# Prompt attention stores channel-row halves, and the merge stage adds and scales them

## The chip, the cores and the metric

The kernel runs on one core of a Trainium2 chip. The metric is device microseconds of one execution, the median of several; lower is better. Engines are named as in the profile: PE (TensorE), DVE (VectorE), ACT (ScalarE), POOL (GpSimd) and SP (SyncE, which here only issues DMAs).

## The reference

One step of a hybrid decoder layer: a prompt of 2048 tokens and 8 sequences of 8 new tokens. What the change touches is branch B on the prompt (8 heads, 64 value channels, 128 query rows per tile) and the merge of both branches:

```python
s = jnp.where(kpos[None, :] <= qpos[:, None], s, -jnp.inf)
p = jax.nn.softmax(s, axis=-1).astype(v.dtype)
return jnp.einsum('bhqk,bkhv->bqhv', p, v)
...
mla_o = mla_mixer(q_nope, q_pe, c_kv, k_pe, w_uk, w_uv) * jax.nn.silu(g_m)
p_mla = mla_o @ w_br_mla
merged = jax.nn.sigmoid(mg_r) * p_ret + jax.nn.sigmoid(mg_m) * p_mla
y = x + merged @ w_out
```

Everything is float32. The kernel splits each matmul operand into a high and a low part (`fp32r`), so a product is three matmuls (`three`, L66 to L68), and a value tile carries its high part in 64 channels and its low part in the next 64.

## The kernel before

The program runs stage after stage: `front` (norm, input projection, the small projections), `decode` (the paged attention of the new tokens), `attend` (prompt attention) and `merge` (gates, both branch projections, output projection, final norm). The change touches `attend` and `merge`.

`attend` runs 64 steps `g`, 8 for each head. A step handles query tiles i and 15-i (i = g mod 8), together always 17 key blocks of 128, in five groups `j` of at most four blocks (NGR = 5). Three steps overlap: scores of step g+1, transposes and first products of step g, last products of step g-1. Each engine's order is written by hand in its `step`:

- PE: `scores(j)` (three matmuls of a group into bank j), `turn(j)` (transposes of the probabilities into bank 5 or 6), `values(g, j)` (products with the value tile into bank 7), and `folded` (L1916), between `turn(1)` and `scores(3)`. Bank 7 is one: `values(g, 0)` waits until the result of step g-1 is out of it (semaphore `out`).
- ACT: first in a step the copy of one half of bank 7 into `ot` (L1773, `oc`), then `high(0)`, `high(1)` (L1754), the exponentials `exps` (L1767), and `high(2)` to `high(4)` between them.
- DVE: `peak(0)`, `peak(1)` (row maxima, L1812), `sums` (L1826 and L1829: row sums and their reciprocals), `join` (L1833: adds bank 7's other half to `ot`), `low(0)` (L1802), `peak(2)`, `result` (L1841: scales by the row factors into `out`), `low(1)`, `peak(3)` and so on. `turn(j)` needs `low(j-2)`, `values(g, j)` needs `low(j)`.
- SP: `load(r)` fetches K, Q and V of two heads, each head when the products of its predecessor in the buffer are done (4 MB a head, seven DMAs, L1715 to L1718), and `store(r-1)` (L1724) writes 1 MB for two heads to the DRAM tensor `OA` (token rows, 512 channels).

PE's `folded` multiplies `ot` (channels of high and low part on the partitions, queries on the free axis) by a stack of two 64 x 64 identities: it adds the two halves and turns queries onto the partitions.

`merge` runs 8 blocks of 256 tokens. A block multiplies 24 matmuls for each of 8 chunks `k` of channels (`br`), and then the output projection (`y`) for two token tiles. SP's `main(n+1)` (L2034 to L2040) fetches the operands of the next block when `br(n, 7)` is done. PE's `turn(n+1)` (L2176) sits between the output projections of the two tiles and transposes `oa` into banks 0 and 1. DVE's `gated(n+1)` (L2133, L2135) multiplies that by the gate `gm` and makes the low part; ACT's `gated` (L2097) makes the high part in between. Both stand after the first tile's final norm in their engines' order.

Of the kernel before, what the change touches and what calls it, by code (L numbers as in the profile page):

```python
# [1631 lines left out]
def attend(nc, T, early):  # L1632
# [7 lines left out]
    with ExitStack() as ctx:  # L1640
        sb, ps, sem = kit(nc, ctx)
        ident, hide, one_r = sb("t_ident", [P, P]), sb("t_hide", [P, P], F32R), sb("t_one_r", [P, P], F32R)
        hide_raw = sb("t_hide_raw", [P, P])
# [6 lines left out]
        total, den, rinv = sb("t_total", [P, 2, NGR]), sb("t_den", [P, 2, 2]), sb("t_rinv", [P, 2, 2])  # L1650
        ot = sb("t_ot", [P, 2, P])
        fold = sb("t_fold", [P, VD])
        out = sb("t_out", [P, 2, TILES, 2 * VD])
        w_raw = sb("t_w_raw", [P, 1, D_MODEL])
        bk = ps("t_bank", [P, 8, 512])
# [5 lines left out]
        by_group, by_tile, by_step = "qk mxs ex tp hi lo".split(), "red nm".split(), "dn rc pv oc jn of out".split()  # L1661
# [3 lines left out]
        consts, ready, stored = sem("t_consts"), sem("t_ready"), sem("t_stored")  # L1665
        w_in, w_high, w_low = sem("t_w_in"), sem("t_w_high"), sem("t_w_low")
        block = ctx.enter_context(nc.Block())
# [35 lines left out]
        @block.sync  # L1703
        def _(sp):
            for x in S:
                sp.sem_inc(S[x], CR[x])
            sp.dma_start(ident[:], T["ident"]).then_inc(consts, 16)
            sp.dma_start(hide_raw[:], T["hide"]).then_inc(consts, 16)

            def load(r):  # L1710
                for u in range(2):
                    step_done(sp, "pv", r, HS * (u + 1) - 1 - PAIR)
                    h = 2 * r + u
                    for x in range(2):
                        sp.dma_start(kt[u][x][0:NOPE].bitcast(F32), T["KT"][ds(h, 1), x].rearrange("a d t -> (a d) t")).then_inc(zin[u], 16)  # L1715
                        sp.dma_start(kt[u][x][NOPE:QD].bitcast(F32), T["PE"][x]).then_inc(zin[u], 16)
                        sp.dma_start(qt[u][x][:].bitcast(F32), T["QT"][ds(h, 1), x].rearrange("a d t -> (a d) t")).then_inc(zin[u], 16)
                    sp.dma_start(vt[u][:].bitcast(F32), T["VS"][:, ds(h, 1), :].rearrange("(t p) a c -> p t (a c)", p=P)).then_inc(zin[u], 16)  # L1718
# [7 lines left out]
            load(0)  # L1726
            for r in range(1, NH // 2):
                load(r)
                store(r - 1)
            store(NH // 2 - 1)  # L1730
            sp.wait_ge(stored, 16 * (NH // 2))

        @block.gpsimd
        def _(g):
            g.wait_ge(consts, 32)
            g.tensor_copy(hide[:], hide_raw[:]).then_inc(ready, 1)
            g.tensor_copy(one_r[:], ident[:]).then_inc(ready, 1)
            for i, (w, src, c) in enumerate(early):
                g.dma_start(w_raw[:], T[src][c * P:(c + 1) * P, :].rearrange("(a p) n -> p a n", p=P)).then_inc(w_in, 16)
                g.wait_ge(w_in, 16 * i + 16)  # L1740
# [3 lines left out]
                g.wait_ge(w_low, i + 1)  # L1744

        @block.scalar
        def _(a):
            def step(r, g, first, mid, last):
# [8 lines left out]
                def exps(e, k0=0, k1=NGR):  # L1757

                    lo, hi = of_tile(g + 1, e)
                    s = (g + 1) % 2  # L1760
                    tile_done(a, "nm", r, g + 1, e)
                    for j in range(lo + k0, min(hi, lo + k1)):
                        n = groups(g + 1)[j][4] * P
                        if e == 0:
                            group_done(a, "tp", r, g - 1, NGR - 1)
                            step_done(a, "rc", r, g - 1)
# [25 lines left out]
        def _(v):  # L1792
# [4 lines left out]
            def step(r, g, first, mid, last):  # L1797
# [50 lines left out]
                if mid:  # L1848
                    sums()
# [414 lines left out]
```

## Time and profile before

| | us |
|---|---|
| median of three runs | 2701.02 (2699.16 to 2702.49) |
| the profiled execution | 2702.32, of which 2700.5 from first to last instruction |
| PE busy | 2521.9 (93%) |
| DVE busy | 1472.5 (55%) |
| ACT busy | 1070.2 (40%) |
| `attend`, from the first scores to the last store's issue | some 1743.5 to 2272.4 |
| `merge`, from its first DMA to the end | 2279.6 to 2700.5 |

Times in the rows are microseconds from the first instruction. PEld rows are weight loads of PE and overlap PE. Matmul ends are modelled, so a sequence of PE rows is read from its starts. SPq rows are the DMA instructions that SP issues; "to landing" counts from the issue to the last byte's semaphore.

### The profile page before, as it was taken

How to read it: one execution, taken by the hardware profiler on the slowest of the kernel's cores; microseconds unless marked ns; L12 is line 12 of the kernel's file. 1: busy time of each engine (PE TensorE's matmuls, PEld its weight loads, DVE VectorE, ACT ScalarE, POOL GpSimd, SP SyncE). 2: the span in 40 equal slices, each digit the busy share in tenths (PEclk: the TensorE clock that was granted, in tenths of full speed). 3: DMA queues.
4: the chain of work that ended last, by engine and by line, in shares of the span. 5: the costliest groups of instructions: out<-in, count | busy, mean ns of one | idle time of the engine just before them, and what ended most of it. 6: DMA issues, size and time to landing. Idle time of an engine off the chain costs nothing. (4 is left out here: it accounts for less than half of the span.)

```text
span 2700.5 us, 43909 instructions
## 1 busy us (share of the span) xinstructions
PE 2521.9 (93%) x15725; PEld 2227.3 (82%) x15725; DVE 1472.5 (55%) x2836; ACT 1070.2 (40%) x2351; POOL 581.1 (22%) x446
## 2 busy tenths in 40 slices
PE   6999999999999999999789998399999996899998
PEld 6999987788878887788678887388888886799987
DVE  3345543355434544355358888188888885323232
ACT  3233431234313432233246665177777774211111
POOL 0014212124002320123115556130000000222322
PEclk9999999999999999999879999599999998999999
DMA  6678775778767876567444430523333302443431
GB/s 178 191 192 220 206 208 163 203 216 224 214 201 200 223 214 183 157 166 201 137 160 133 133 124 19 135 80 73 87 72 88 74 22 87 160 159 121 160 121 52
DMA packets 470442, 402.17 MB, mean 149 GB/s; under 512 B 50577, under 2 KB 419346, under 8 KB 463058
## 3 DMA queue, kind: packets, MB, share of 16 engines
q1 hardware_dynamic: 466690, 386.51, 50.5%
q10 hardware_dynamic: 2384, 8.65, 0.9%
q0 software_dynamic: 1152, 4.19, 0.5%
q8 instruction: 127, 2.08, 0.3%
q14 instruction: 89, 0.73, 0.1%
HBM read 297.82 MB, written 139.18 MB: 162 GB/s over the span
## 5 line engine op out<-in xcount | busy, mean ns | idle before, releaser
L66 PE MATMUL a_bank<-a_h_hi,a_w_hi 128*128 128x512 f32 (+3 forms) x1680 | 608.7, 362 | 20.2 <-DVE a_w_lo L755 15.1
L68 PE MATMUL a_bank<-a_h_hi,a_w_lo 128*128 128x512 f32 (+3 forms) x1680 | 596.5, 355 | 0.0
L67 PE MATMUL a_bank<-a_h_lo,a_w_hi 128*128 128x512 f32 (+3 forms) x1680 | 596.2, 355 | 0.0
L66 PEld LDWEIGHTS a_bank<-a_h_hi,a_w_hi 128*128 128x128 f32 (+1 forms) x1680 | 315.9, 188 | 67.6 <-DVE a_w_lo L755 18.7
L68 PEld LDWEIGHTS a_bank<-a_h_hi,a_w_lo 128*128 128x128 f32 (+1 forms) x1680 | 315.4, 188 | 44.2
L572 ACT ACTIVATE a_w_hi<-a_w_raw 128x1024 fp32r<-128x1024 f32 x168 | 175.0, 1043 | 437.1 <-PE a_bank L68 291.2
L67 PEld LDWEIGHTS a_bank<-a_h_lo,a_w_hi 128*128 128x128 f32 (+1 forms) x1680 | 316.2, 188 | 38.7
L755 DVE TENSOR_TENSOR a_w_lo<-a_w_raw,a_w_hi 128x1024 fp32r<-128x1024 f32 x168 | 204.6, 1218 | 203.9 <-ACT a_w_hi L572 203.9
L1754 ACT ACTIVATE t_pt<-t_bank 128x512 fp32r<-128x512 f32 (+3 forms) x320 | 171.2, 535 | 130.8 <-PE t_bank L1896 128.2
L1802 DVE TENSOR_TENSOR t_pt<-t_bank,t_pt 128x512 fp32r<-128x512 f32 (+3 forms) x320 | 194.5, 608 | 48.5 <-ACT t_pt L1754 45.0
L1812 DVE TENSOR_REDUCE t_mx<-t_bank 128x1 f32<-128x512 f32 (+3 forms) x320 | 192.1, 604 | 36.3 <-PE t_bank L1888 28.7
L1767 ACT ACTIVATE t_prob<-t_bank,t_nm 128x512 f32<-128x512 f32 (+3 forms) x320 | 196.7, 626 | 37.5 <-DVE t_nm L1819 36.4
L1907 PE MATMUL t_bank<-t_pt,t_vt 128*128 128x256 f32 x1088 | 190.1, 299 | 7.4 <-DVE t_pt L1802 6.3
L1309 POOL TENSOR_TENSOR p_nat<-p_lat,p_nat 128x1024 fp32r<-128x1024 f32 x64 | 152.3, 2379 | 153.1 <-DVE p_nat L1395 153.1
L768 DVE COPY a_zo<-a_bank 128x512 f32<-128x512 f32 (+2 forms) x90 | 53.7, 597 | 221.2 <-PE a_bank L68 221.1
L1896 PE MATMUL t_bank<-t_ident,t_prob 128*128 128x128 f32 x1088 | 172.4, 274 | 0.4 <-DVE t_pt L1802 0.4
L1907 PEld LDWEIGHTS t_bank<-t_pt,t_vt 128*128 128x128 f32 x1088 | 146.3, 189 | 28.0 <-DVE t_pt L1802 22.6
L66 PE MATMUL t_bank<-t_kt,t_qt 96*128 96x512 f32 (+3 forms) x320 | 133.1, 416 | 32.3 <-DMA t_vt<-between_VS 30.8
L1896 PEld LDWEIGHTS t_bank<-t_ident,t_prob 128*128 128x128 f32 x1088 | 129.4, 141 | 17.9 <-issue 0.9
L493 POOL TENSOR_TENSOR m_zs<-m_zs,m_sin 128x1024 f32<-128x1024 f32 (+1 forms) x17 | 39.5, 2324 | 411.4 <-DMA m_cs<-in_cs_pe 411.4
L67 PE MATMUL t_bank<-t_kt,t_qt 96*128 96x512 f32 (+3 forms) x320 | 118.4, 370 | 0.0
L68 PE MATMUL t_bank<-t_kt,t_qt 96*128 96x512 f32 (+3 forms) x320 | 118.2, 369 | 0.0
(323 smaller groups left out, 5278.1 us busy)
## 6 DMA issues: line engine op xcount, KB each, us to landing
a_w_raw<-in_w_in SPq DMA_DIRECT2D x164, 512.0 KB, 4.4
between_zT<-a_zo SPq DMA_DIRECT2D x164, 256.0 KB, 3.4
between_LAT<-in_lat_pool SPq DMA_DIRECT2D x256, 128.0 KB, 2.5
p_lat<-between_LAT SPq DMA_DIRECT2D x64, 512.0 KB, 3.2
y_mg<-between_zT SPq DMA_DIRECT2D x112, 128.0 KB, 2.5
t_qt<-between_QT SPq DMA_DIRECT2D x16, 768.0 KB, 12.5
a_x<-in_x_prompt SPq DMA_DIRECT2D x16, 512.0 KB, 5.3
m_zt<-between_zT SPq DMA_DIRECT2D x16, 512.0 KB, 4.7
```

The costliest lines, as they stand in the source:

```text
L66: pe.matmul(out, lh, rh, start=start, stop=False)
L67: pe.matmul(out, lh, rl, start=False, stop=False)
L68: return pe.matmul(out, ll, rh, start=False, stop=stop)
L572: a.activation(w_hi[:, i % 2, :, 0:m], w_raw[:, i % 2, :, 0:m], ACT.Copy).then_inc(w_his, 1)
L755: v.tensor_tensor(w_lo[:, i % 2, :, 0:m], w_raw[:, i % 2, :, 0:m], w_hi[:, i % 2, :, 0:m].bitcast(F32), ALU.subtract).then_inc(w_los, 1)
L1309: g.tensor_tensor(nat[t % 3][1][0:rows, 0:n], src, nat[t % 3][0][0:rows, 0:n].bitcast(F32), ALU.subtract).then_inc(S["nl"], 1)
L1754: a.activation(pt[:, c % 4, 0:n, 0], bk[:, 5 + c % 2, 0:n * P].rearrange("p (m q) -> p m q", q=P), ACT.Copy).then_inc(S["hi"], 1)
L1767: a.activation(prob[:, s, j, 0:n], bk[:, j, 0:n], ACT.Exp, bias=nm[:, s, e:e + 1], scale=SCALE, accum_out=total[:, s, j:j + 1]).then_inc(S ...
L1802: v.tensor_tensor(pt[:, c % 4, 0:n, 1], bk[:, 5 + c % 2, 0:n * P].rearrange("p (m q) -> p m q", q=P), pt[:, c % 4, 0:n, 0].bitcast(F32), A ...
L1812: v.tensor_reduce(mx[:, s, j:j + 1], bk[:, j, 0:n * P], AX.X, ALU.max).then_inc(S["mxs"], 1)
L1896: i = p.transpose(bk[:, 5 + c % 2, m * P:(m + 1) * P], prob[:, g % 2, j, m * P:(m + 1) * P], ident[:])
L1907: i = p.matmul(bk[:, 7, 2 * P * e:2 * P * (e + 1)], vt[u][:, k0 + m], pt[:, c % 4, m].rearrange("p x q -> p (x q)"), start=(k0 + m == 0), ...
```

## The change

In `attend`, `folded`, `sums` and `result` go. The accumulators of the exponentials keep all row sums of the whole stage in one tile (`total`, zeroed by POOL at the start). `join` moves to where `result` stood and is what now releases bank 7 (semaphore `ad`). Its 128 x 256 output goes to DRAM as it is, each step by a DMA of its own (128 KB, runs of 512 bytes, to the new tensor `OAP`). `ot` has two buffers; ACT's copy of step n waits for the landing of the store of step n-2. SP's order is rewritten: `load(r + 1, u)` comes ahead of `store(r, 7)` or `store(r, 15)`. At the end one DVE sum, one PE transpose and one DVE reciprocal make all the row factors at once, and a DMA writes them to `RINV`. POOL's weight loads keep their order.

In `merge`, PE's `turn` goes, with the load of the identity. `main` fetches the two halves (four DMAs of 256 KB onto 64 partitions each) and the row factors, broadcast over the channels (two of 256 KB), in place of `oa` (512 KB): nine DMAs a block for four. DVE's `gated` is three passes over 128 x 1024 for one, ahead of the low part.

```diff
-            def store(r):
-
-                step_done(sp, "out", r, PAIR - 1)
-                c = ds(2 * VD * r, 2 * VD)
-                sp.dma_start(T["OA"][:, c].rearrange("(t p) n -> p t n", p=P), out[:, r % 2]).then_inc(stored, 16)
-
...
+            def load(r, u):
+                step_done(sp, "pv", r, HS * (u + 1) - 1 - PAIR)
+                h = 2 * r + u
+                for x in range(2):
+                    sp.dma_start(kt[u][x][0:NOPE].bitcast(F32), T["KT"][h, x]).then_inc(zin[u], 16)
+                    sp.dma_start(kt[u][x][NOPE:QD].bitcast(F32), T["PE"][x]).then_inc(zin[u], 16)
+                    sp.dma_start(qt[u][x][:].bitcast(F32), T["QT"][h, x]).then_inc(zin[u], 16)
+                sp.dma_start(vt[u][:].bitcast(F32), T["VS"][:, ds(h, 1), :].rearrange("(t p) a c -> p t (a c)", p=P)).then_inc(zin[u], 16)
+
+            def store(r, g):
+                k, h, n = g % HS, 2 * r + g // HS, PAIR * r + g
+                step_done(sp, "ad", r, g)
+                to = T["OAP"][h].rearrange("p (t q) -> p t q", q=P)[:, k:TILES - k:TILES - 1 - 2 * k]
+                sp.dma_start(to, ot[:, n % 2]).then_inc(stored[n % 2], 16)
+
+            load(0, 0)
+            load(0, 1)
+            for r in range(NH // 2):
+                for g in range(PAIR):
+                    if g in (HS - 1, PAIR - 1) and r + 1 < NH // 2:
+                        load(r + 1, g // HS)
+                    store(r, g)
+            sp.wait_ge(inverted, 1)
+            sp.dma_start(T["RINV"].rearrange("h (t q) -> (h t) q", q=P), rinv[:]).then_inc(kept, 16)
+            sp.wait_ge(kept, 16)
...
                 if last:
                     step_done(a, "pv", r, g - 1)
-                    step_done(a, "of", r, g - 2)
-                    a.activation(ot[:], bk[:, 7].rearrange("p (e x q) -> p e x q", e=2, x=2)[:, :, 1], ACT.Copy).then_inc(S["oc"], 1)
+                    n = PAIR * r + g - 1
+                    if n >= 2:
+                        a.wait_ge(stored[n % 2], 16 * (n // 2))
+                    a.activation(ot[:, n % 2], bk[:, 7].rearrange("p (e x q) -> p e x q", e=2, x=2)[:, :, 1], ACT.Copy).then_inc(S["oc"], 1)
...
-                def sums():
+                def result():
+                    step_done(v, "oc", r, g - 1)
+                    one = ot[:, (PAIR * r + g - 1) % 2]
+                    v.tensor_tensor(one, bk[:, 7].rearrange("p (e x q) -> p e x q", e=2, x=2)[:, :, 0], one, ALU.add).then_inc(S["ad"], 1)
+
+                if not first and mid:
                     group_done(v, "ex", r, g, NGR - 1)
-                    step_done(v, "out", r, g - 2)
-                    for e in range(2):
-                        b0, b1 = of_tile(g, e)
-                        i = v.tensor_reduce(den[:, g % 2, e:e + 1], total[:, g % 2, b0:b1], AX.X, ALU.add)
-                    i.then_inc(S["dn"], 1)
-                    step_done(v, "dn", r, g)
-                    v.reciprocal(rinv[:, g % 2], den[:, g % 2]).then_inc(S["rc"], 1)
-
-                def join():
-                    step_done(v, "oc", r, g - 1)
-                    v.tensor_tensor(ot[:], bk[:, 7].rearrange("p (e x q) -> p e x q", e=2, x=2)[:, :, 0], ot[:], ALU.add).then_inc(S["jn"], 1)
-
-                def result():
-                    b, k = (g - 1) % 2, (g - 1) % HS
-                    u = (g - 1) % PAIR // HS
-                    step_done(v, "of", r, g - 1)
-                    if r >= 2 and g == 1:
-                        v.wait_ge(stored, 16 * (r - 1))
-                    v.tensor_tensor(out[:, r % 2, k:TILES - k:TILES - 1 - 2 * k, u * VD:(u + 1) * VD],
-                                    bk[:, 7, 2 * P:2 * P + 2 * VD].rearrange("p (e c) -> p e c", e=2),
-                                    rinv[:, b].rearrange("p (e c) -> p e c", c=1).to_broadcast([P, 2, VD]), ALU.mult).then_inc(S["out"], 1)
-
+                    v.tensor_reduce(den[:], total[:].rearrange("p h t k -> p (h t) k"), AX.X, ALU.add).then_inc(added, 1)
+                if not first and not mid:
+                    v.wait_ge(flipped, 1)
+                    v.reciprocal(rinv[:], bk[:, 0, 0:P]).then_inc(inverted, 1)
                 if first:
                     peak(0)
                     peak(1)
-                if mid:
-                    sums()
-                if last:
-                    join()
...
-                        step_done(p, "out", r, g - 1)
+                        step_done(p, "ad", r, g - 1)
...
-                def folded():
-
-                    step_done(p, "jn", r, g - 1)
-                    for e in range(2):
-                        i = p.matmul(bk[:, 7, 2 * P + VD * e:2 * P + VD * (e + 1)], ot[:, e], fold[:], start=True, stop=True)
-                    i.then_inc(S["of"], 1)
...
+                if mid and not first:
+                    p.wait_ge(added, 1)
+                    p.transpose(bk[:, 0, 0:P], den[:], ident[:]).then_inc(flipped, 1)
...
-                sp.dma_start(oa[:], T["OA"][p0, :].rearrange("(a p) n -> p a n", p=P)).then_inc(main_in, 16)
+                parts = T["OAP"].rearrange("(k e) (x v) t -> x e v k t", e=2, x=2)
+                for x, dst in enumerate((oa[:], oa_l)):
+                    for e in range(2):
+                        sp.dma_start(dst[VD * e:VD * e + VD], parts[x, e, :, :, p0]).then_inc(main_in, 16)
+                for e in range(2):
+                    each = T["RINV"].rearrange("(k e) t -> e k t", e=2)[e:e + 1, :, p0]
+                    sp.dma_start(scale[VD * e:VD * e + VD], each.to_broadcast([VD, FC, W])).then_inc(main_in, 16)
...
-                v.wait_ge(main_in, 64 * n + 64)
-                at(v, "turn", n)
+                v.wait_ge(main_in, 144 * n + 144)
                 at(v, "aol", n - 1)
-                v.tensor_tensor(gm[:], bk[:, 0:2].rearrange("p a (c t) -> p (a c) t", c=2), gm[:], ALU.mult).then_inc(S["gated"], 1)
+                v.tensor_tensor(oa[:], oa[:], oa_l, ALU.add).then_inc(S["whole"], 1)
+                at(v, "whole", n)
+                v.tensor_tensor(gm[:], oa[:], gm[:], ALU.mult).then_inc(S["opened"], 1)
+                at(v, "opened", n)
...
-                    if a == 0 and n + 1 < NB:
-                        turn(n + 1)
```

## Rows read from the trace of the kernel before

**Rows 1.** Busy time by stretch, attend's steady part: engines, clock, DMA share, GB/s.
```profile
1755.00:2272.50 517.50, 504.83 (x3488) 444.66 (x3487) 443.49 (x1199) 372.91 (x1013) 25.64 (x19) 1.00 0.27 65
```
**Rows 2.** Groups by line in 1755 to 2272.5: busy, mean ns | idle before <-releaser.
```profile
L1916 PE MATMUL t_bank<-t_fold,t_ot 128*128 128x64 f32 x256 | 40.7, 281 | 4.4 <-DVE t_ot L1833 3.0
...
L1833 DVE TENSOR_TENSOR t_ot<-t_bank,t_ot 128x256 f32<-128x256 f32 x64 | 25.9, 405 | 1.2 <-ACT t_ot L1773 1.2
...
L1841 DVE TENSOR_TENSOR t_out<-t_bank,t_rinv 128x128 f32<-128x128 f32 x64 | 18.1, 283 | 0.8 <-PE t_bank L1916 0.8
```
**Rows 3.** Timeline of a step with i = 1: start, us, engine, line.
```profile
1957.15 0.41 ACT L1754 ACTIVATE t_pt<-t_bank 128x256 fp32r<-128x256 f32 x1
...
1957.84 0.41 DVE L1802 TENSOR_TENSOR t_pt<-t_bank,t_pt 128x256 fp32r<-128x256 f32 x1
...
1958.97 0.68 DVE L1802 TENSOR_TENSOR t_pt<-t_bank,t_pt 128x512 fp32r<-128x512 f32 x1
...
1959.58 0.96 PE L1907 MATMUL t_bank<-t_pt,t_vt 128*128 128x256 f32 x6
...
1960.38 0.28 PE L66 MATMUL t_bank<-t_kt,t_qt 96*128 96x256 f32 x1
```
**Rows 4.** Timeline of a step with i = 3, first DVE, then PE.
```profile
1974.96 0.68 DVE L1802 TENSOR_TENSOR t_pt<-t_bank,t_pt 128x512 fp32r<-128x512 f32 x1
...
1976.29 0.40 PE L66 MATMUL t_bank<-t_kt,t_qt 96*128 96x512 f32 x1
```
**Rows 5.** Timeline of SP: first and last DMA of a load, a store behind another.
```profile
1818.49 0.45 SPq L1715 DMA_DIRECT2D t_kt<-between_KT  x1
...
1821.65 0.43 SPq L1718 DMA_DIRECT2D t_vt<-between_VS  x1
...
1887.14 13.64 SPq L1724 DMA_DIRECT2D between_OA<-t_out  x1
```
**Rows 6.** The six loads' last DMA, L1718: min/median/max to landing.
```profile
DMA to landing us min/median/max: 16.6/17.4/18.0
```
**Rows 7.** The three stores L1724 that stand behind a load: the same.
```profile
DMA to landing us min/median/max: 18.9/19.1/20.0
```
**Rows 8.** Timeline of ACT: the copies into ot around the first load.
```profile
1819.00 0.40 ACT L1773 ACTIVATE t_ot<-t_bank 128x256 f32<-128x256 f32 x1
...
1834.94 0.41 ACT L1773 ACTIVATE t_ot<-t_bank 128x256 f32<-128x256 f32 x1
```
**Rows 9.** Stretches within and after a wait of PE in merge, columns of rows 1.
```profile
2632.00:2633.00 1.00, 0.00 (x0) 0.00 (x0) 0.00 (x0) 0.00 (x0) 0.00 (x0) 1.00 1.02 284
2637.00:2638.00 1.00, 1.00 (x5) 1.00 (x5) 0.00 (x0) 0.00 (x0) 1.00 (x2) 0.50 0.82 245
```
**Rows 10.** Chain that ended last, merge's first block and a later one: start, us.
```profile
2281.58 6.86 DMA y_gm<-between_zT
...
2290.57 1.24 DVE y_gm L2133
...
2292.92 1.24 DVE y_ao_lo L2135
...
2384.84 0.87 PE y_bank L2176 x8
```
**Rows 11.** Timeline of merge's third block: SP, DVE and PE.
```profile
2375.47 0.47 SPq L2037 DMA_DIRECT2D y_gm<-between_zT  x1
...
2388.80 1.22 DVE L2133 TENSOR_TENSOR y_gm<-y_bank,y_gm 128x1024 f32<-128x1024 f32 x1
...
2397.86 0.28 PE L66 MATMUL y_bank<-y_ao_hi,y_wm_hi 128*128 128x256 f32 x1
```
**Rows 12.** DMA issues: engine, count, KB each, median us to landing.
```profile
between_KT<-m_kt_hi SPq DMA_DIRECT2D x32, 128.0 KB, 2.7
...
y_gm<-between_zT SPq DMA_DIRECT2D x8, 512.0 KB, 7.3
```
**Rows 13.** SP's own waits at the end of attend: total, times, longest.
```profile
SPq L1640 <- DMA between_OA<-t_out: 4.7, 1, 4.7
```

More of the change, by code:

```diff
@@ L1664, in attend @@
         zin = [sem(f"t_zin{u}") for u in range(2)]
-        consts, ready, stored = sem("t_consts"), sem("t_ready"), sem("t_stored")
+        consts, ready = sem("t_consts"), sem("t_ready")
+        stored = [sem(f"t_stored{x}") for x in range(2)]
         w_in, w_high, w_low = sem("t_w_in"), sem("t_w_high"), sem("t_w_low")
+        added, flipped, inverted, kept = sem("t_added"), sem("t_flipped"), sem("t_inverted"), sem("t_kept")
         block = ctx.enter_context(nc.Block())
@@ L1720, in store @@
-            def store(r):
-                step_done(sp, "out", r, PAIR - 1)
-                c = ds(2 * VD * r, 2 * VD)
-                sp.dma_start(T["OA"][:, c].rearrange("(t p) n -> p t n", p=P), out[:, r % 2]).then_inc(stored, 16)
[L1726 to L1731, printed above, removed]
+            sp.dma_start(hide_raw, T["hide"]).then_inc(consts, 16)
@@ L1737, in _, with fetch, split @@
             g.tensor_copy(one_r[:], ident[:]).then_inc(ready, 1)
-            for i, (w, src, c) in enumerate(early):
+            def fetch(i):
+                w, src, c = early[i]
+                if i:
+                    g.wait_ge(w_low, i)
+                else:
+                    g.wait_ge(ready, 3)
                 g.dma_start(w_raw[:], T[src][c * P:(c + 1) * P, :].rearrange("(a p) n -> p a n", p=P)).then_inc(w_in, 16)
+            def split(i):
+                w, src, c = early[i]
@@ L1744, in _, with step @@
                 g.wait_ge(w_low, i + 1)
+            def step(r, g_, first, mid, last):
+                i, m = divmod(PAIR * r + g_ - 4, 4)
+                if 0 <= i < len(early) and m == 0:
+                    fetch(i)
+                elif 0 <= i < len(early) and m == 1:
+                    split(i)
+            over(g, step)
         @block.scalar
@@ L1787, in step @@
                     exps(1, 1)
+            a.wait_ge(ready, 1)
             over(a, step)
@@ L1873, in _ @@
         def _(p):
-            p.wait_ge(ready, 4)
+            p.wait_ge(ready, 3)
             def step(r, g, first, mid, last):
@@ L1932, in step @@
                     turn(1)
-                if last:
-                    folded()
                 if first:
@@ L1975, in merge @@
         bk = ps("y_bank", [P, 8, 512])
-        per = dict(turn=1, gated=1, aoh=1, aol=1, br=DC, mul=DC, add=DC, mh=DC, ml=DC, y=4, res=4, sq=2, mean=2, rs=2, fin=2)
+        per = dict(whole=1, opened=1, gated=1, aoh=1, aol=1, br=DC, mul=DC, add=DC, mh=DC, ml=DC, y=4, res=4, sq=2, mean=2, rs=2, fin=2)
         CR = {k: 2 * n for k, n in per.items()}
         S = {k: sem("y_" + k) for k in per}
-        consts, gained, wh, wl, halved = (sem("y_" + x) for x in "consts gained wh wl halved".split())
+        gained, wh, wl, halved = (sem("y_" + x) for x in "gained wh wl halved".split())
         wload = [sem(f"y_wl{x}") for x in range(2)]
@@ L2168, in _ @@
         def _(pe):
-            pe.wait_ge(consts, 16)
-            def turn(n):
-                pe.wait_ge(main_in, 64 * n + 64)
-                at(pe, "gated", n - 1)
-                for c in range(FC):
-                    for a in range(W // P):
-                        i = pe.transpose(bk[:, c // 2, (c % 2) * W + a * P:(c % 2) * W + (a + 1) * P],
-                                         oa[:, a, c * P:(c + 1) * P], ident[:])
-                i.then_inc(S["turn"], 1)
-            turn(0)
             for n in range(NB):
                 w = width(n)
-                pe.wait_ge(main_in, 64 * n + 64)
+                pe.wait_ge(main_in, 144 * n + 144)
                 if w == WL:
```

44 lines of the change are left out of this document (17 added, 27 removed).

## The prediction

> **What bounds the kernel now.** I read the busy time by stretch first. In `attend`'s steady part PE is busy 504.8 of 517.5 us, DVE 443.5, ACT 372.9, at full granted clock; DMA engines stand at 0.27 [rows 1]. That looks like a stage bound by PE, and `folded` looks like a cost of 40.7 us plus its wait [rows 2]. The groups by line already say otherwise: PE waits for DVE in front of `folded`, and matmul ends are modelled, so a short stall hides in "busy". So I followed single steps in the timeline. A step lasts about 8.1 us (517.5 / 64). Its loop runs through three engines: ACT's copy of bank 7 and `high(0)`, then DVE's `low(0)`, `peak(2)`, a result, `low(1)`, then PE's `values(1)` and `scores(4)`, DVE's last `peak`, ACT's exponentials, and the next copy. What an edit is worth is how much sooner `scores(4)` starts, not the PE time it removes.
>
> **Part 1, the step.** PE loses `folded` (64 times 0.64 us). DVE loses two short sums, a reciprocal, and the scaling of 0.283; the add of 0.405 takes the scaling's place [rows 2].
> - A step with i = 1: `high(0)` ends at 1957.15 + 0.41 = 1957.56. `low(0)` now starts at 1957.84, because sums and join stand ahead of it. Freed of them it starts at about 1957.60, so `peak(2)` too comes 0.24 sooner; the add costs about 0.12 more than the scaling, so `low(1)` starts at 1958.85 instead of 1958.97 and ends at 1959.53. `values` no longer finds six products ready at 1959.58: the first two go ahead, the other four start when `low(1)` is done. Six took 1960.38 - 1959.58 = 0.80, so four take 0.5, and `scores(4)` starts at 1960.04 in place of 1960.38 [rows 3]. Gain 0.34.
> - A step with i = 3: here `low(0)` already waits for `high(0)` and not for the join. The add alone changes the order: `low(1)` slips from 1974.96 by 0.12, ends at 1975.76, four products take 0.5, and `scores(4)` starts at 1976.3, as it does now (1976.29) [rows 4]. Gain 0.
> - The other six kinds of step, walked the same way, gave 0.1 to 0.35 and 0.24 on average over the eight. 64 x 0.24 = **-15 us**. The ends are 0 (all like i = 3) and 64 x 0.64 = -41 (PE alone sets the pace). I stay nearer to the lower end, since the loop of dependencies is what the timeline shows.
>
> **Part 2, the new wait.** ACT's copy of step n now waits until the store of step n-2 has landed. A 128 KB store to DRAM lands 2.7 us after its issue where the queue is free [rows 12], far less than two steps. But six of the 64 stores (steps 7 and 15 of every pair of heads but the last) are issued right behind a 4 MB load, on the same queue. The load starts when products of that step are done (1818.49) and its last DMA is issued at 1821.65, 3.2 to 3.8 us later over the six [rows 5]; that lands after 17.4 us in the median [rows 6], so 20.7 us after the load's start on average. The three stores that stand behind a load today landed 19.1 us after their issue, where the same store alone lets SP wait 4.7 us [rows 7, 13]: the queue serves them after the load. SP itself was held 13.64 us in one [rows 5]. The 1 MB stores landed 2.7 us after the load's end, so I give a store of 128 KB 0.4 us: 21.1 us after the load's start. The copy that needs it is the second after that of step 7: 1834.94 [rows 8], 16.45 us after the load's start, or 15.8 with the gain of two steps (0.32 and 0.34). So **ACT stands still 5.3 us, six times, +32 us**. Queued behind that copy are ACT's `high(0)`, `high(1)` and the exponentials; DVE's `low(0)` waits for these, PE's `turn(2)` for `low(0)`. PE has only `turn(0)`, `scores(2)`, `turn(1)` and `scores(3)` left, which it does anyway; the loop of part 1 passes through this copy, so I let nothing of it be hidden. The store behind it (step 8) lands with it and costs nothing. Ends: 4.5 (some slack) to 5.8 (no gain in the steps), so 27 to 35.
>
> PE would be idle about 5 us each time. The trace has one such wait in `merge`: at 2632 to 2633 PE does nothing and the granted clock is still 1.00; at 2637 to 2638 PE is busy all the time and the clock is 0.50, that is 1.2 instead of 2.4 GHz [rows 9]. Up to 3 us of half speed, at worst 18 us over the six; but `attend` has slack on PE, and a wait of 5.2 may end too soon. I take 1 us each: **+6**. The Trainium skill (DMA: Bandwidth & Descriptors, section "Anatomy of one DMA") gives a DMA 2.0 us fixed and its bytes at 436 GB/s, which for 128 KB is an estimate of 2.3 us and would make this wait vanish. It agrees with the stores that have the queue to themselves, and the rows behind a load do not follow it.
>
> **Part 3, the end of `attend`.** The last step loses fold and scaling (some 0.66 + 0.28 us) and stores 128 KB plus 64 KB of factors where SP waited 4.7 us for 1 MB [rows 13]; by [rows 12] 2.7, a little more for the second. The sum over all rows, one transpose and one reciprocal stand beside the last products. **-3 us** (-1 to -4).
>
> **Part 4, `merge`.** PE loses the eight transposes, 0.87 us in each of seven blocks [rows 10]: **-6**, if nothing else comes late there. DVE's `gated` grows by two passes of 1.22 us, and `main` from 2 MB in four DMAs to 3 MB in nine.
> - Steady blocks: the last operand lands at 2375.47 + 8, by the median 7.3 at 2382.8 [rows 11, 12]. One more MB costs 3 to 5 us: 4.7 us is what a whole 1 MB store took with all latency [rows 13], 5 is the attend load's rate (4 MB in 20.7). That is 2386 to 2388, before DVE comes to `gated` at 2388.80. From the gate's start to the end of the low part it is 2294.2 - 2290.57 = 3.6 us [rows 10], so with two more passes that is done at 2388.80 + 3.6 + 2.5 = 2394.9; PE needs it at 2397.86, or 0.87 sooner without the turn, 2397.0 [rows 11]. It is hidden, with 2 us to spare.
> - The first block has no cover. The operands landed at 2281.58 + 6.86 = 2288.4 and the low part was done at 2294.2 [rows 10], 5.8 later. Now: operands 2.5 to 5 later (no load of the identity first), then three passes, ACT and the low part, 6.3 us: 3 to 5.5 later, and a colder PE. **+4**.
> - In the second block `main` also arrives late (first weights ahead of it), but PE no longer stands at the turn for it; I take 0, within 2.
>
> **Sum.** Against the profiled execution of 2702.32 (span 2700.5): -15 + 32 + 6 - 3 - 6 + 4 = **+18 us**, 2720. The median of the runs lies 1.3 lower, so I forecast 2719. Its own range, from the ends above: 2704 to 2740.
>
> **The rivals.**
> - *PE's order sets the pace.* For it: PE 98% busy. Against it: PE's waits for DVE inside the steps. Then each step gains 0.64, -41, and the stall grows to 5.9 (two shorter steps ahead of it), +36; with clock +6 and the other parts -5: -4, **2697**.
> - *The stores do not queue.* If small stores slip past the load, or land in time, the six stalls go: -15 - 5 = -20, **2681** (2655 with the rival above). For it: nothing but unqueued landings. Against it: rows 7. This one decides the sign: it turns faster once the stall is under 2 us.
> - *The merge's operands come late in every block.* Six of the nine DMAs fill only half the partitions, and two repeat the same bytes to 64 partitions; no row shows such a broadcast at work alone. From 2 us beyond 2388.80 every us later is paid seven times; 3 us is +21, **2740**. The Trainium skill (DMA: Bandwidth & Descriptors, section "Rules for kernel authors") says that two transfers to disjoint partition halves serialize and that one over 128 partitions should be used. This kernel would pay it only past those 2 us.
>
> **How the numbers follow.** The forecast 0.57, PE's pace 0.18, no queueing 0.10, late operands 0.12, anything else 0.03. What a measurement can tell from no change is 0.2%, 5.4 us: below 2695.6 is faster, above 2706.4 slower. Slower: the forecast without its lower tail (0.45) and late operands (0.12), 0.57. Same: that tail (0.12, its gain per step near 0.4) and most of PE's pace (0.11), 0.23. Faster: no queueing, the rest of PE's pace, and the unnamed, 0.20. Eight in ten: 2688 to 2740; it leaves out most of the unqueued case below and some of late operands above.
>
> **What would show it.** Right: six waits of ACT's copy of 4.5 to 6 us, put down to the DMA into `OAP`, each 21 us after a load's start, with PE idle for about as long; stores behind loads landing in some 17 us and the others in 2 to 3; steps elsewhere 0.1 to 0.35 us shorter, and PE waiting in front of `values`; no wait of PE for `gated` in steady blocks; a later first product in `merge`. Wrong: copies without a wait of a DMA; steps shorter by 0.6; or PE waiting for DVE's low part in every block of `merge`.

## The result and the profile after

The changed kernel takes 2736.06 us (median of 4 runs, 2733.24 to 2740.08); the kernel before, 2700.97 (4 runs). The ratio is 1.0133, 95% interval 1.0121 to 1.0145: slower by 35 us. Its profiled execution took 2740.08 us, span 2738.3, mean granted clock 0.956 of full speed (before 0.966).

The spans differ by 37.8 us. Marks that both traces have (first product of a kind, first issue of a line) split that by stage:

| stretch | before, us | after, us | difference |
|---|---|---|---|
| start to the first scores of `attend` (not changed) | 1743.6 | 1746.2 | +2.7 |
| first scores to ACT's first copy into `ot` | 18.5 | 18.5 | 0 |
| `attend`, ACT's first to its last copy into `ot` | 508.4 | 537.4 | +29.0 |
| last copy to `merge`'s first DMA | 9.1 | 5.4 | -3.7 |
| `merge`'s first DMA to its first product with `ao` | 14.6 | 22.0 | +7.4 |
| from there to the second block's | 58.6 | 62.6 | +4.0 |
| from there to the eighth block's, six turns | 270.9 | 269.1 | -1.8 |
| from there to the end | 76.8 | 77.0 | +0.2 |

The first line is no effect: over all the runs below, that untouched stretch moves by up to 12 us (1737.0 to 1749.4). Each kernel has one profile, so stages are compared here, not spans.

`attend` by stretch and its groups by line (columns of [rows 1] and [rows 2]):

```profile
1757.70:2303.00 545.30, 499.60 (x3233) 428.93 (x3231) 416.13 (x947) 370.49 (x1013) 27.36 (x20) 0.97 0.28 71
...
L1849 DVE TENSOR_TENSOR t_ot<-t_bank,t_ot 128x256 f32<-128x256 f32 x64 | 26.6, 415 | 0.3 <-ACT t_ot L1801 0.3
L1801 ACT ACTIVATE t_ot<-t_bank 128x256 f32<-128x256 f32 x64 | 25.2, 394 | 39.0 <-DMA between_OAP<-t_ot 26.4 <-PE t_bank L1915 12.6
```

PE was idle for 13 us of its 517.5 before and is idle for 46 of 545 now, and the clock is no longer full. The second group names the cause: ACT's copy waits 26.4 us for a DMA. The waits of the same stretch (total, times, longest):

```profile
ACT t_ot L1801 <- DMA between_OAP<-t_ot: 26.4, 6, 4.9
...
PE t_bank L1904 <- DVE t_pt L1827: 25.1, 7, 4.5
...
PE t_bank L1915 <- DVE t_ot L1849: 11.0, 45, 0.3
```

Six waits of the copy, and PE's turns stand behind them for nearly as long. The third row is small and everywhere: PE now waits in front of `values` for the add. The first of the six, ACT's copies and then SP's issues around the load (start, us; compare [rows 8] and [rows 5]):

```profile
1820.86 0.40 ACT L1801 ACTIVATE t_ot<-t_bank 128x256 f32<-128x256 f32 x1
...
1828.71 0.41 ACT L1801 ACTIVATE t_ot<-t_bank 128x256 f32<-128x256 f32 x1
...
1840.85 0.38 ACT L1801 ACTIVATE t_ot<-t_bank 128x256 f32<-128x256 f32 x1 [4.32 <-DMA between_OAP<-t_ot]
...
1820.32 0.45 SPq L1715 DMA_DIRECT2D t_kt<-between_KT  x1
...
1823.48 0.43 SPq L1718 DMA_DIRECT2D t_vt<-between_VS  x1
1823.96 19.56 SPq L1724 DMA_DIRECT2D between_OAP<-t_ot  x3
```

The load's first DMA is issued at 1820.32, the store of step 7 behind its last at 1823.96, and the copy that needs that store goes 20.5 us after the load's start. All 64 stores, landing (compare [rows 7]):

```profile
DMA to landing us min/median/max: 1.8/1.9/17.3
```

A store of 128 KB lands in 1.9 us where the queue is free and in 17.3 behind 4 MB. And the clock, in stretches before, after and some time after that wait (columns of [rows 1]; the clock stands third from the end):

```profile
1836.00:1838.00 2.00, 2.00 (x15) 1.77 (x14) 0.86 (x3) 0.53 (x3) 0.00 (x0) 1.00 1.18 262
...
1843.00:1845.00 2.00, 2.00 (x11) 1.79 (x10) 1.92 (x4) 0.60 (x1) 0.00 (x0) 0.50 0.22 66
...
1849.00:1851.00 2.00, 2.00 (x17) 1.83 (x16) 1.10 (x5) 1.95 (x8) 0.00 (x0) 1.00 0.00 0
...
1842.35 1.09 PE L1904 MATMUL t_bank<-t_ident,t_prob 128*128 128x128 f32 x4 [3.92 <-DVE t_pt L1827]
```

PE was idle from about 1838.4 to 1842.35 (last row), then runs at 1.2 GHz and only later at 2.4 again.

In `merge`, the chain of work that ended last, first block (start, us; compare [rows 10]):

```profile
2307.54 0.37 SPq L2035
...
2312.46 10.86 DMA y_gm<-between_zT
2323.35 1.24 DVE y_oa L2139
2324.61 1.24 DVE y_gm L2141
2325.87 1.24 DVE y_gm L2143
2327.12 1.06 ACT y_ao_hi L2104
2328.21 1.24 DVE y_ao_lo L2145
2329.49 0.58 PE y_bank L66
...
2372.12 12.58 DMA y_fgain<-in_final_norm_gain
```

The last operand is issued 4.9 us after the first (before 2.0) and lands 10.9 later (before 6.86); then come three passes of DVE, not one. The last row is a second wait, in the second block: the load of the last norm's gain. DMA issues and, in the third block, SP and DVE (compare [rows 12] and [rows 11]):

```profile
y_ao_lo<-between_RINV SPq DMA_DIRECT2D x16, 256.0 KB, 9.1
y_gm<-between_zT SPq DMA_DIRECT2D x8, 512.0 KB, 11.5
...
2415.83 0.37 SPq L2035 DMA_DIRECT2D y_ro_hi<-between_ROT  x1
...
2420.72 0.89 SPq L2044 DMA_DIRECT2D y_gm<-between_zT  x1
...
2431.81 1.23 DVE L2139 TENSOR_TENSOR y_oa<-y_oa,y_ao_hi 128x1024 f32<-128x1024 f32 x1 [1.07 <-DMA y_gm<-between_zT]
```

`gm` took 7.3 us to land and takes 11.5, and DVE waits for it in every block but the second, where the gain is later still.

What reaches PE of this is read from one block's first product with `ao` to the next block's. Before, the six turns after the second block took 45.09 to 45.10 us, the last 45.46. Now they take 46.69, 44.19, 44.19, 45.16, 44.32 and 44.55. So the second, third and last gain the whole 0.9 us of the transposes, and what the six lack is in the first (2.5 us) and in the fourth and fifth (1.1). The first turn begins where PE has stood in the second block and then finds its clock low (a PE row, then columns of [rows 1]):

```profile
2392.13 0.58 PE L66 MATMUL y_bank<-y_ao_hi,y_wm_hi 128*128 128x256 f32 x1 [5.10 <-DVE y_ao_lo L2145]
...
2392.00:2397.00 5.00, 4.87 (x23) 4.87 (x24) 3.11 (x6) 1.15 (x2) 0.56 (x1) 0.50 0.01 3
```

### The profile page after: what moved, and what is told of

Its sections match the earlier page's. It is cut to its first block and busy times, and to the rows that moved or that the text cites. A ratio compares the mean times of both kernels' runs of the same rounds, so it can differ in the third digit from the quotient of the medians.

```text
span 2738.3 us, 43029 instructions
## 1 busy us (share of the span) xinstructions
PE 2513.8 (92%) x15406; PEld 2208.8 (81%) x15406; DVE 1463.2 (53%) x2596; ACT 1068.3 (39%) x2351; POOL 581.2 (21%) x447
## 5 line engine op out<-in xcount | busy, mean ns | idle before, releaser
L66 PE MATMUL a_bank<-a_h_hi,a_w_hi 128*128 128x512 f32 (+3 forms) x1680 | 608.9, 362 | 21.7 <-DVE a_w_lo L755 16.4
L1915 PE MATMUL t_bank<-t_pt,t_vt 128*128 128x256 f32 x1088 | 201.5, 309 | 19.7 <-DVE t_ot L1849 11.0
L1904 PE MATMUL t_bank<-t_ident,t_prob 128*128 128x128 f32 x1088 | 178.0, 280 | 25.1 <-DVE t_pt L1827 25.1
L1915 PEld LDWEIGHTS t_bank<-t_pt,t_vt 128*128 128x128 f32 x1088 | 154.8, 197 | 55.1 <-DVE t_pt L1827 25.4
## 6 DMA issues: line engine op xcount, KB each, us to landing
t_qt<-between_QT SPq DMA_DIRECT2D x16, 768.0 KB, 12.5
```

Of the source, the lines that this page charges most:

```text
L66: pe.matmul(out, lh, rh, start=start, stop=False)
L1904: i = p.transpose(bk[:, 5 + c % 2, m * P:(m + 1) * P], prob[:, g % 2, j, m * P:(m + 1) * P], ident[:])
L1915: i = p.matmul(bk[:, 7, 2 * P * e:2 * P * (e + 1)], vt[u][:, k0 + m], pt[:, c % 4, m].rearrange("p x q -> p (x q)"), start=(k0 + m == 0), ...
```

## The experiments

The theory after the result: in `attend`, 26 us of waits for a buffer whose store stands behind a load on one queue, some 10 us of slow clock behind them, and a gain of only 8 us in the steps; in `merge`, operands that land later than the prediction allowed. Rivals: the copies wait for something else that merely ends there; the repeated factors, the half-filled partitions or the queue make the operands late.

**A third buffer.** `ot` gets three buffers, so that a copy waits for the store three steps back.

```
-        ot = sb("t_ot", [P, 2, 2, P])
+        ot = sb("t_ot", [P, 3, 2, P])
...
-                    if n >= 2:
-                        a.wait_ge(stored[n % 2], 16 * (n // 2))
...
+                    if n >= 3:
+                        a.wait_ge(stored[n % 3], 16 * (n // 3))
...
```

> The changed kernel with a third buffer for the joined result, so that ACT's copy of step n waits for the store of step n-3; nothing else differs. Theory (six stores queue behind the loads and hold ACT): a store behind a load lands about 21 us after the load's start, the copy that now needs it comes 24 us after it, so the six waits (26.4 us) and the slow clock after them go. Attend's 64 steps take 8 x 63.9 us less what the last step lacks, about 500 us between first and last copy instead of 537.4; the median falls from 2736 by 37 to about 2699, level with the kernel before. Rival (the steps are paced elsewhere, ACT's wait is mostly hidden or comes back as other waits): at most 10 to 15 us go, 2722 to 2727.

Measured: 2699.74 us (median of 10), ratio to before 0.9994, 0.9984 to 1.0004. ACT's copies, and the landing of the stores:

```profile
L1801 ACT ACTIVATE t_ot<-t_bank x64: 383/397/417, 1758.5 to 2258.9; 128x256 f32<-128x256 f32 x64
its engine sat idle before it (us, times) until:
  PE t_bank L1915: 11.9, 24
...
DMA to landing us min/median/max: 1.8/1.9/17.5
```

First to last copy 500.4 us, 37.0 less than 537.4. The stores behind loads are as late as they were; nobody waits for them now. So the whole loss of `attend` was the buffer and what followed from it: 26.4 of waits, which leaves 10.6 for the clock. The six disturbed groups of eight steps say the same: 70.07 us on average (69.5 to 70.6), against 63.94 undisturbed. 6.1 a time is 4.4 of wait and 1.7 of slow running. In the trace of the changed kernel this last part goes with the time that PE then spends at a granted clock of 0.50: 1.2 and 1.5 us are lost where it is 3.4 us, 1.7 where it is 5.5 to 5.7, and 2.6 where it is 6.8. Without the stall the change of `attend` gains 8.0 us (508.4 to 500.4), no more, and `merge` gives that back.

**The store ahead of the load.** Two buffers as in the changed kernel; SP issues the step's store first, then the load.

```
+                    store(r, g)
                     if g in (HS - 1, PAIR - 1) and r + 1 < NH // 2:
                         load(r + 1, g // HS)
-                    store(r, g)
```

> The changed kernel with two buffers, but SP issues the store of steps 7 and 15 ahead of the next head's load instead of behind it. Theory (queue order is the cause): the store lands in about 2 us, the load starts some 3 us later. The store of the following step is now the one behind the load; it lands about 24.5 us after the products of step 7 and is needed about 24 us after them, so 0 to 1 us of wait is left at each of six places. Gain 31 to 37 us, median 2699 to 2705. Rival (any store beside 4 MB of traffic is slow, wherever it stands): waits of 4 us remain, 2730 to 2736.

Measured: 2701.01 us (10 runs), ratio 1.0000, 0.9989 to 1.0011; eight steps take 63.95. SP around the first load, and the landing:

```profile
1825.79 0.45 SPq L1715 DMA_DIRECT2D t_kt<-between_KT  x1
...
1829.03 0.43 SPq L1718 DMA_DIRECT2D t_vt<-between_VS  x1
1833.52 16.22 SPq L1724 DMA_DIRECT2D between_OAP<-t_ot  x3
...
DMA to landing us min/median/max: 1.7/1.9/13.2
```

The store of step 7 is ahead of the load now. That of step 8, issued at 1833.52, is the late one: it lands 13.2 us after, at 1846.74 in the trace, and the copy that needs it starts at 1846.83. So the order of issue removes the stall with 0.1 us to spare; the third buffer leaves 3.1 us at that place (the store lands at 1834.74, the copy that needs it starts at 1837.80). The order on the queue is the cause; either edit removes it.

**No factor loads.** The factors are loaded for the first block only: two DMAs of 256 KB less in each later one.

```
-                for e in range(2):
+                for e in range(2 if n == 0 else 0):
...
```

> The changed kernel, whose merge fetches the row factors for the first block alone; the later blocks multiply by what is in the tile, so the prompt's output lacks the right factors from the second block on. Theory A (the broadcast of the factors to 64 partitions is what makes the operands late): gm lands 3.5 to 4 us sooner after the block's first load (15.3 us now), 11.5; no wait for it in DVE after the second block, merge some 5 us shorter. Theory B (the loads onto half the partitions are what is slow): 1 us sooner at most.

One run, 2728.43 us; `attend` is disturbed as in the changed kernel. DMA issues:

```profile
y_gm<-between_zT SPq DMA_DIRECT2D x8, 512.0 KB, 9.2
```

From a block's first issue `gm` now lands after 12.7 us (mean over blocks three to eight; changed kernel 16.4, before 9.0). DVE waits for no operand of the gate after the first block, and the six turns take 265.6 us: 5.3 less than before, about six times 0.87 and so the whole gain of the transposes. The second block's product comes 3.6 us sooner after the first's. So the factors make half of the 7.4 us by which the operands are late. The six turns are 3.5 us shorter than in the changed kernel, but 2.4 of this lie in the first of them (46.69 to 44.30): PE now stands 1.5 us in the second block in place of 5.1, and its clock stays up behind that (columns of [rows 1]):

```profile
2385.00:2390.00 5.00, 5.00 (x44) 5.00 (x45) 3.11 (x6) 1.15 (x2) 0.56 (x1) 1.00 0.01 3
```

44 products in 5 us, and 23 in the same place of the changed kernel. In the changed kernel and all eight runs of this section this first turn exceeds 44.19 us by 0.1 to 2.7, within 0.2 us of half the time that PE spends in it at a clock of 0.50. And where the merge is left as it is, the six turns take 267.0 to 269.1 us from run to run, so this one run shows a gain of 1.4 to 3.5 us.

**Joined halves.** The stores go to two channel rows of 128 partitions (two of 64 KB a step), and `merge` loads each half with one DMA over 128 partitions in place of two over 64.

```
-                    for e in range(2):
-                        sp.dma_start(dst[VD * e:VD * e + VD], parts[x, e, :, :, p0]).then_inc(main_in, 16)
+                    sp.dma_start(dst, parts[x, :, :, p0]).then_inc(main_in, 16)
...
```

> The changed kernel with the halves laid out in DRAM so that the merge fetches each by one DMA of 512 KB over 128 partitions instead of two over 64; attend stores each step's result by two DMAs of 64 KB. The factors are loaded as before. Theory A (the broadcast makes the operands late): the four quarter loads took 4.9 us together, two full ones take 3 to 4.5; gm lands 0.5 to 2 us sooner. Theory B (half the partitions): they take 3 us and gm lands 2 us or more sooner, merge 4 us shorter. Attend stays as it is, within 2 us.

One run, 2733.18 us. DMA issues:

```profile
y_gm<-between_zT SPq DMA_DIRECT2D x8, 512.0 KB, 12.3
```

`gm` lands 16.2 us after the first issue (the same mean; changed kernel 16.4, and 16.2 to 16.4 in the other runs with its merge); the six turns take 268.5 (269.1). Half partitions are not the cause, and two issues fewer don't help either. The Trainium skill (DMA: Bandwidth & Descriptors, "Rules for kernel authors") advises one transfer over 128 partitions in place of two over halves; here the runs show no gain from it.

**The add first.** Three buffers, and DVE adds the two halves ahead of `low(0)` instead of behind `peak(2)`.

```
+                if last:
+                    result()
                 if mid:
                     low(0)
                 if first:
                     peak(2)
-                if last:
-                    result()
```

> Three buffers as before, and DVE's add of bank 7 stands ahead of low(0), where the join stood in the kernel before, instead of behind peak(2). In the changed kernel PE waits for that add ahead of values(0) in 45 steps (11 us in all), DVE waits for high(0) with nothing to do, and a head takes 63.9 us instead of 64.95. Theory (a loop of dependencies through ACT, DVE and PE sets the pace, and the add lies in it between peak(2) and low(1)): taken out of there it lets low(1) start up to 0.35 us sooner, a step gains 0.2 to 0.35, a head takes 61.3 to 62.3 us, the median 2680 to 2687. Rival (PE's or ACT's own order sets the pace): at most the 11 us of PE's wait or less go, a head takes 63 us or more, 2692 to 2700.

Measured: 2681.13 us (4 runs), ratio to before 0.9919, 0.9901 to 0.9937: faster than both kernels. Eight steps take 61.46 us (63.94 with the add behind `peak(2)`, 64.95 before). The same kind of step (i = 1) in the changed kernel, undisturbed, and then here: ACT's copy, DVE, and the first product of `scores(4)`:

```profile
1828.71 0.41 ACT L1801 ACTIVATE t_ot<-t_bank 128x256 f32<-128x256 f32 x1
...
1829.42 0.42 DVE L1827 TENSOR_TENSOR t_pt<-t_bank,t_pt 128x256 fp32r<-128x256 f32 x1 [0.32 <-ACT t_pt L1779]
...
1830.36 0.41 DVE L1849 TENSOR_TENSOR t_ot<-t_bank,t_ot 128x256 f32<-128x256 f32 x1
1830.69 0.68 DVE L1827 TENSOR_TENSOR t_pt<-t_bank,t_pt 128x512 fp32r<-128x512 f32 x1
...
1832.01 0.29 PE L66 MATMUL t_bank<-t_kt,t_qt 96*128 96x256 f32 x1
```

```profile
1948.06 0.40 ACT L1801 ACTIVATE t_ot<-t_bank 128x256 f32<-128x256 f32 x1
...
1948.49 0.42 DVE L1849 TENSOR_TENSOR t_ot<-t_bank,t_ot 128x256 f32<-128x256 f32 x1
1948.83 0.41 DVE L1827 TENSOR_TENSOR t_pt<-t_bank,t_pt 128x256 fp32r<-128x256 f32 x1
...
1949.83 0.69 DVE L1827 TENSOR_TENSOR t_pt<-t_bank,t_pt 128x512 fp32r<-128x512 f32 x1
...
1951.15 0.28 PE L66 MATMUL t_bank<-t_kt,t_qt 96*128 96x256 f32 x1
```

In the changed kernel DVE stands idle 0.32 us in front of `low(0)`, since ACT's `high(0)` is not done, and then has the add in front of `low(1)`. With the add moved into that idle time, `low(1)` starts 1.77 us after the copy and not 1.98, and `scores(4)` 3.09 after it and not 3.30. One rival is that bank 7 comes free sooner and so `values(0)` starts sooner. But `scores(4)` follows the start of `low(1)` by 1.32 us in both, and in the step with i = 3 by 1.31 in both (there `low(1)` starts 2.14 after the copy and not 2.47): the gain comes by way of `low(1)`.

**The fold back, without use.** As the run before, with the two old products per pair in their old place, on the sum and into a bank that nothing reads. It adds PE's work and its wait for the add, nothing on DVE.

```
+                if last:
+                    step_done(p, "ad", r, g - 1)
+                    for e in range(2):
+                        p.matmul(bk[:, 7, 2 * P + VD * e:2 * P + VD * (e + 1)], ot[:, (PAIR * r + g - 1) % 3, e], ident[:, 0:VD], start=True, stop=True)
```

> As early_add, and PE does the fold's two matmuls again in the place where they stood (they wait for the add and write columns of bank 7 that nothing reads before they are overwritten), so 0.64 us of work a step, 41 us in all, without the sums and the scaling behind it. Theory (dependencies set the pace): PE has the room, a head takes at most 1.5 us longer than in early_add, the median at most 12 us longer. Rival (PE's order sets the pace): 0.45 to 0.64 us a step come back, 3.6 to 5.1 us a head, 29 to 41 us in the median.

Measured: 2697.72 us (10 runs), ratio to before 0.9984, 0.9974 to 0.9994; eight steps 63.68. PE's group:

```profile
L1937 PE MATMUL t_bank<-t_ident,t_ot 128*128 128x64 f32 x256 | 37.6, 270 | 2.8 <-DVE t_ot L1849 2.8
```

Between both expectations: 2.2 us in eight steps, 0.28 a step, 16.6 us in all, of 37.6 us of work. Less than half of the fold is on the path. In the step with i = 1 `low(1)` starts 1.78 us after the copy, as without the fold, and `scores(4)` 3.32 after it and not 3.09: there PE's own order is the later of the two.

**Two loads moved in merge.** As the add first, with the factors issued from ACT's queue and the gain's load ahead of the first block's `x`.

```
-                    sp.dma_start(scale[VD * e:VD * e + VD], each.to_broadcast([VD, FC, W])).then_inc(main_in, 16)
...
                 if n == 0:
+                    sp.dma_start(fgain[:], T["final_norm_gain"].to_broadcast([P, D_MODEL])).then_inc(gained, 16)
                     sp.wait_ge(wl, len(pieces))
                     load_x(0)
...
-                if n == 0:
-                    sp.dma_start(fgain[:], T["final_norm_gain"].to_broadcast([P, D_MODEL])).then_inc(gained, 16)
...
+                    a_.dma_start(scale[VD * e:VD * e + VD], each.to_broadcast([VD, FC, W])).then_inc(scaled, 16)
...
```

> As early_add, with two changes in merge: SP issues the load of the final norm's gain ahead of the second block's operands (DVE waited 7.9 us for it there), and the row factors are fetched from ACT's queue beside the other operands of a block instead of behind them on SP's. Theory (the broadcast loads are slow by their own and hold up what is queued behind them): gm lands 12 to 13.5 us after a block's first load instead of 16.5, no wait of DVE for operands from the third block on, the six blocks between the second and the last take 265.5 us instead of 269.1, the second block's gate starts 3 to 7 us sooner; in all 7 to 11 us below early_add. Rival (all DMAs share the same engines, so the queue makes no difference): gm and factors land at 16 us as before and only the gain's 3 to 6 us go.

Measured: 2686.96 us (4 runs), ratio to before 0.9943, 0.9925 to 0.9961: no better than the run with the add first, and its `merge` is worse. First DMA to the second block's first product 88.9 us (85.3 there), the six turns 274.7 (268.5), with:

```profile
y_ao_lo<-between_RINV ACTq DMA_DIRECT2D x16, 256.0 KB, 9.2
y_oa<-between_OAP SPq DMA_DIRECT2D x16, 256.0 KB, 8.8
...
y_gm<-between_zT SPq DMA_DIRECT2D x8, 512.0 KB, 12.5
```

The halves take 8.8 us in place of 6.5 and `gm` 12.5 in place of 10.9: the factors on another queue go beside the others and slow them. In the first block SP also takes 8.0 us to issue its seven loads, where nine took 4.9. The traced execution is the longest of the four (2696.80 us; the others 2686.44 to 2687.43), so how much of this the others pay is not shown. The theory that the order on SP's queue makes the operands late falls; the rival, that all of them share the same engines, stands. The Trainium skill (DMA: Bandwidth & Descriptors, "Issuing engines are not separate DMA queues") says that SP and ACT feed the same engines, which these three rows bear out.

**The gain's load alone.** Half of the run before: the gain's load stands ahead of the first block's `x`, and the factors stay on SP's queue.

> As early_add (2681.1 us), but the load of the last norm's gain (1 MB, one row repeated to all partitions) is issued ahead of the first block's load of x and of the second block's operands, and no longer behind them; the factors stay on SP's queue as in early_add. One half of what the run `mended` changed, alone. Theory: in early_add and in the changed kernel DVE waits about 8 us for that gain in the second block, and the factors' move to ACT's queue was what made `mended` slow; then this kernel loses the wait and comes to 2673 to 2678 us, with the first DMA of merge to the second block's first product near 77 us in place of 85.3. Rival: the queue is full there, so what the gain no longer waits the operands behind it do; then the stretch stays at 84 to 87 us and the time at 2679 to 2684 us. If it is instead as slow as `mended` (2687), the gain's place was the cause there.

Measured: 2677.26 us (4 runs, 2672.35 to 2681.64), ratio to before 0.9909, 0.9888 to 0.9930. The interval overlaps that of the add first, so the time alone doesn't tell them apart; the trace does, in part (the load is 512 KB by its row, not 1 MB):

```profile
y_fgain<-in_final_norm_gain SPq DMA_DIRECT2D x1, 512.0 KB, 5.7
```

DVE's wait for it, 8.2 us in the run with the add first, is gone. But first DMA to second product is 82.6 us against 85.3: only 2.7 is won, because the second block's operands land 76.4 us after the first DMA here and 76.6 there, and DVE now waits for these. So neither number was right: the wait was real, but all except 2.7 us of it is taken up by the next one. It also bears on the run before: the gain's place was not what cost there, which leaves the move to ACT's queue (medians 2686.96 and 2677.26; the executions do not overlap).

## Why the prediction was right or wrong

The sign and the range were right, by the mechanism named as likeliest: six waits of the copy, each put down to the store behind a load. The measured 2736 is 17 us above the forecast of 2719, inside the range and inside the forecast's own range of 2704 to 2740. It lies nearer to the 2740 of late operands, but not by that mechanism: in the later blocks late operands cost PE some 1 us. That the total stayed below 2740 is in part luck: five terms missed upward by 3 to 7 us each, and the store wait, too high by 5.6, took some of it back. By its terms (differences of the profiled executions, the untouched start left out):

| term | predicted, us | measured, us | from |
|---|---|---|---|
| steps | -15 | -8.0 | third buffer: 508.4 to 500.4 |
| store wait | +32 | +26.4 | row of the waits |
| clock after it | +6 | +10.6 | third buffer: 37.0 less 26.4 |
| end of `attend` | -3 | -3.7 | last copy to first DMA |
| first block of `merge` | +4 | +7.4 | 14.6 to 22.0 |
| second block | 0 | +4.0 | 58.6 to 62.6 |
| the turns | -6 | -1.8 | six turns |
| sum | +18 | +34.9 | |

- **The steps.** The choice between the ends, the loop of dependencies over PE's 0.64, held: PE lost 40.7 us of work and the steps gained 8. The size was half. In the step with i = 1 the walk of `low(0)`, `peak(2)`, the add and `low(1)` came out to within 0.02 us (`low(1)` ends 2.66 after the copy at 1828.71; the prediction's 1959.53 is 2.64 after its copy, the row below). The term that was off is the last one: from the end of `low(1)` to `scores(4)` it takes 0.64 (1831.37 to 1832.01) where "four take 0.5" was put. The gain was 0.19, not 0.34. And the step with i = 3, called 0, lost 0.12 (7.89 us before, 8.01 with the third buffer); that with i = 7 lost 0.03, so not every kind gained 0.1 or more. What the prediction did not see was that the add behind `peak(2)` leaves DVE idle in front of `low(0)`: it took the order as given.

```profile
1956.89 0.40 ACT L1773 ACTIVATE t_ot<-t_bank 128x256 f32<-128x256 f32 x1
```

- **The store wait.** The right copies, queue and place. 4.4 us each in place of 5.3: the copy came 20.5 us after the load's start, not 21.1, and it would have been ready 16.2 after it, not 15.8, since the steps had gained less. The rival that stores don't queue is refuted by the landing of 17.3 us; the Trainium skill's 2.3 us (an estimate from DMA: Bandwidth & Descriptors, "Anatomy of one DMA", as in the prediction; the page fits its formula to DMAs issued from GpSimd, and these stores are issued by SP) is near the unqueued stores' 1.9 only.
- **The clock.** 1 us a wait was a choice between 0 and 3, on the argument that `attend` has slack on PE. It measured 1.7, mostly in the second step after the wait (9.0 to 10.0 us in five of six, against 7.69 undisturbed). That PE at half speed then sets the pace is a reading of the trace: the loss grows with the time at 1.2 GHz, from 1.2 us for 3.4 to 2.6 us for 6.8. No run held the clock up while the wait stayed.
- **First block of `merge`.** Operands were put 2.5 to 5 us later; they came 7.0 later: 3.0 for nine issues in place of five (the identity's was one), 4.0 in the landing. The turn that falls away gives back 2.1, and two passes cost 2.5.
- **Second block.** Taken as 0 within 2. The gain's load is queued behind the second block's operands; these are a megabyte more, and a wait of 1.2 us before became 7.9. The prediction looked at `main` in that block and not at what SP issues behind it. The gain's place alone is worth 2.7 us of it, as the last run shows; behind it stand the operands themselves.
- **The turns.** Put at -6, by 0.87 us in each of seven blocks; the six turns behind the second block gave 1.8 in place of 5.2. The price of the added megabyte was 3 to 5 us; it was 7.4. The operands land 15.2 to 17.7 us after the block's first issue, and DVE waits 0.3 to 2.8 us for them. Yet the blocks hide this, as the prediction said, with less to spare: PE waits for the low part in one of the six turns, 0.7 us, and three of the six gained the whole 0.9. Of the 3.6 us that are lacking, 2.5 lie in the first turn, behind PE's wait of 5.1 us in the second block, at a granted clock of 0.50. So the term failed by the block that was taken as 0, and by a slow clock behind it, which the prediction counted for `attend` and for the first block of `merge` alone. The rival of late operands in every block does not hold.
- **PE's order as the pace** (2697) is refuted as the cause of the step's length in the changed kernel; it is partly right for the sequence with the add first, where the fold costs 0.28 a step, with PE's order the later in the step with i = 1.

What remains open: the untouched part before `attend` differs by up to 12 us between runs, for a reason that no run here looked into. How the 3.7 us for 512 KB of factors divide into issue time, repeated reads and many small pieces was not tried either.

## What to carry to other kernels

A store that nobody waits for can stand behind a large load; as soon as a buffer is reused on its completion, look at what its queue issues just ahead of it, and give one buffer more or issue the store first. Work taken off an engine gains only up to the next operand in the loop, so after such a removal look where the engine now idles and move what is left there: here the removal gained 8 us, and moving one add 18.5 more. A load that grows must be followed to everything issued behind it on the queue, not only to its own reader. And where a wait reaches PE, price the slow clock behind it too: here it added 1.7 us to each 4.4 in `attend`, and 2.5 us in `merge`.

## What the runs showed of the hardware

- Waits of some 4.4 us, in which PE stands idle for 3.7 to 4.5, cost 1.7 us more behind them: the granted clock was 0.50 at 1843 to 1845, after PE had been idle for 3.9 us, and 1.00 again by 1849. Without the waits it is 1.00 all through the steps (third buffer, 1758.5 to 2258.9). In `merge`, behind 5.1 us of idle PE, 23 products ran in 5 us at 0.50, where 44 ran at 1.00 behind 1.5 us.
- From a block's first issue to the last landing, the two halves in place of `oa` took 9.0 us to 12.7, and 512 KB of factors, a head's row repeated to 64 partitions, took that to 16.4: some 140 GB/s for either 512 KB at the margin, an estimate with SP's issues (0.6 us each) inside. Two issues fewer (the joined halves) landed no sooner. The prediction's 3 to 5 us for the added megabyte, from a lone 1 MB store [rows 13] and `attend`'s load, was too low.
